# A modulation product moved from TensorE to VectorE inside a two-layer diffusion backbone

## What was changed

Layer 1's 24 modulation units and layer 0's last four are formed on VectorE. Their weights come transposed: output columns on the partitions, the 1,024 inputs along a row, two output tiles to a unit. The rows c_ctx and c are loaded to all partitions and put through Silu. For each tile one multiplication with a running sum gives a column; the first twelve of the 28 units need both rows (four instructions), the others one (two instructions). These units have one buffer of the ring for themselves, slot 3, and the feed-forward units the other three. A load into slot 3 waits until VectorE has consumed the unit before it (`dot_used`). The bias is added once for layer 0's four units and once for layer 1's. TensorE's `mod_unit` and `mod_turn` and VectorE's `mod_rows_1` and `mod_out_1` are gone, and `mod_pair`, `turn_pair`, `mod_rows` and `mod_out` run for ten pairs and not twelve.

```diff
+FF_UNITS = [(kind, b, 0) for b in range(FF_BLOCKS) for kind in ("w1", "w3")]
+FF_UNITS += [("w2", j, h) for j in range(4) for h in range(3)]
+DOTS = [("dot0", m, 0) for m in range(20, 24)] + [("dot1", m, 0) for m in range(24)]
+TWO_ROWS = 12
...
-        order += [("m0", 8 + 2 * g, 0), ("m0", 9 + 2 * g, 0)]
+        if g < 6:
+            order += [("m0", 8 + 2 * g, 0), ("m0", 9 + 2 * g, 0)]
...
-    for b in range(FF_BLOCKS):
-        order += [("w1", b, 0), ("mod", 2 * b, 0), ("w3", b, 0), ("mod", 2 * b + 1, 0)]
-    order += [("w2", 0, 0), ("mod", 22, 0), ("w2", 0, 1), ("mod", 23, 0), ("w2", 0, 2)]
-    order += [("w2", j, h) for j in range(1, 4) for h in range(3)]
+    for n, unit in enumerate(FF_UNITS):
+        order.append(unit)
+        if n != 1 and max(n - 1, 0) < len(DOTS):
+            order.append(DOTS[max(n - 1, 0)])
...
+DOT_SLOT = D_RAW - 1
+FF_FIRST = D_AT[("w1", 0, 0)]
+FF_LAST = D_AT[DOTS[-1]]
...
+        if unit == EARLY:
+            u = D_RAW
+        elif unit in DOTS:
+            u = DOT_SLOT
+        elif FF_FIRST <= n <= FF_LAST:
+            ring = (ring + 1) % D_RAW
+            if ring == DOT_SLOT:
+                ring = 0
+            u = ring
+        else:
+            ring = (ring + 1) % D_RAW
+            u = ring
...
+        crow = (at("crow0", place_of["area"] + 4 * 14848, 1024), at("crow1", place_of["cst"] + 4 * C_BAND, 1024))
+        dump = at("dot_dump", place_of["area"] + 4 * 13824, 1024)
...
             def load_dense(n):
                 if D_BEFORE[n] is not None:
-                    sp.wait_ge(S["d_used"], D_BEFORE[n] + 1)
+                    before = DENSE[D_BEFORE[n]]
+                    if before in DOTS:
+                        sp.wait_ge(S["dot_used"], DOT_AT[before] + 1)
+                    else:
+                        sp.wait_ge(S["d_used"], U_AT[before] + 1)
...
+            def dots(n):
+                kind, m, _ = DOTS[n]
+                l, at_ = (0, D_AT[DOTS[n]]) if kind == "dot0" else (1, D_AT[DOTS[n]])
+                if n == 0:
+                    dv.wait_ge(S["silu_c"], 2)
+                dv.wait_ge(d_in[DOT_SLOT], D_ARRIVED[at_])
+                for t in range(2):
+                    w = d_raw[DOT_SLOT][:, 1024 * t:1024 * t + 1024]
+                    for r in ((0, 1) if n < TWO_ROWS else (1,)):
+                        if r == 0 and n + t:
+                            dv.wait_ge(S["dot_dumped"], 2 * n + t)
+                        last = STT(w if r else dump[:], w, 1.0, crow[r][:], ALU.mult, ALU.mult,
+                                   accum_out=modT[:, l, 2 * m + t, r:r + 1])
+                        if r == 0:
+                            last.then_inc(S["dot_dumped"], 1)
+                last.then_inc(S["dot_used"], 1)
...
             for b in range(FF_BLOCKS):
                 dense_low(W0 + 10 + 2 * b)
-                if b:
-                    mod_out_1(2 * b - 1)
-                mod_rows_1(2 * b)
-                dv.wait_ge(S["d_used"], D_AT[("w3", b, 0)] + 1)
+                dots(2 * b)
+                if b == 2:
+                    dot_bias(4, 0, 40, 48)
+                dv.wait_ge(S["d_used"], U_AT[("w3", b, 0)] + 1)
                 for q in range(2):
                     dv.wait_ge(S["ff_sil"], 2 * b + q + 1)
                     TT(sil[q][:], sil[q][:], ps[2 + q][:], ALU.mult).then_inc(S["ff_mul"], 1)
                 dense_low(W0 + 11 + 2 * b)
-                mod_out_1(2 * b)
-                mod_rows_1(2 * b + 1)
                 for q in range(2):
                     n = 2 * b + q
                     dv.wait_ge(S["hidhi_done"], n + 1)
                     TT(hid_tile(FF_KT + n), sil[q][:], hid_tile(n).bitcast(F32), ALU.subtract).then_inc(S["hidlo_done"], 1)
+                dots(2 * b + 1)
+            dv.wait_ge(S["mod_done"], 11)
             for j in range(4):
                 for h in range(3):
                     if (j, h) != (3, 2):
                         dense_low(W0 + 32 + 3 * j + h)
-                    if j == 0:
-                        mod_out_1(21 + h)
-                        if h < 2:
-                            mod_rows_1(22 + h)
+                    if j < 2:
+                        dots(22 + 3 * j + h)
```

More of the change, by code:

```diff
@@ L110 @@
 D_AT = {x: n for n, x in enumerate(DENSE)}
-SPLITS = [x for x in DENSE if x[0] not in ("mod", "m0")]
+SPLITS = [x for x in DENSE if x[0] not in ("dot0", "dot1", "m0")]
 SP_AT = {x: n for n, x in enumerate(SPLITS)}
@@ L117 @@
 EARLY = ("x", 0, 0)
-MOD_PAIRS = [(p, 4 + p) for p in range(4)] + [(2 * p, 2 * p + 1) for p in range(4, 12)]
+MOD_PAIRS = [(p, 4 + p) for p in range(4)] + [(2 * p, 2 * p + 1) for p in range(4, 10)]
+U_AT = {x: n for n, x in enumerate([x for x in DENSE if x not in DOTS])}
+DOT_AT = {x: n for n, x in enumerate(DOTS)}
+DOT_SLOT = D_RAW - 1
+FF_FIRST = D_AT[("w1", 0, 0)]
+FF_LAST = D_AT[DOTS[-1]]
 def dense_places():
     slot, before, arrived = [], [], []
-    last, total, ring = [None] * (D_RAW + 1), [0] * (D_RAW + 1), 0
+    last, total, ring = [None] * (D_RAW + 1), [0] * (D_RAW + 1), -1
     for n, unit in enumerate(DENSE):
[L126 to L129, removed]
+        if unit == EARLY:
[10 more added lines that the diff above has]
+            u = ring
         total[u] += 16
@@ L253, in pack_dense @@
         else:
-            w = {"m0": i["w_mod"][0], "mod": i["w_mod"][1], "x": w_in[:, D_INNER:2 * D_INNER], "z": w_in[:, :D_INNER],
+            w = {"m0": i["w_mod"][0], "dot0": i["w_mod"][0], "dot1": i["w_mod"][1], "x": w_in[:, D_INNER:2 * D_INNER], "z": w_in[:, :D_INNER],
                  "wout": i["ssd_w_out"][0], "w1": i["ffn_w1"][0], "w3": i["ffn_w3"][0], "w2": i["ffn_w2"][0], "q": q,
@@ L261, in pack_dense @@
         t = tiled(w)
+        if kind in ("dot0", "dot1"):
+            t = tiled(w.T)
         out[n, :, :t.shape[1]] = t
@@ L282, in pack_experts, with backbone @@
     return out
-def backbone(nc, xt_in, vecs, wdt_in, bv_in, fw_in, dense, experts_w, consts, out):
+def backbone(nc, xt_in, vecs, wdt_in, bv_in, fw_in, cr_in, dense, experts_w, consts, out):
     es = ExitStack()
@@ L491, in backbone @@
         for n in """consts_in vecs_in x_in0 x_in1 x_in2 x_in3 wdt_in bv_in tri_in rowb_in reload_in spill_out
-            silu_c xres mrow_sb modt_ps mod_done alpha_done band_in wdt_hi wdt_lo
+            silu_c xres dot_used mrow_sb modt_ps mod_done alpha_done band_in wdt_hi wdt_lo
             n_sq n_sum n_rs n_rinv n_bc n_mul n_id n_top n_h n_low
@@ L499, in backbone @@
             q_pre q_rot q_t1 qkv_free q_out v_out
-            mask_r negs_op s_ps s_mx s_nm s_sk s_ske s_exp s_den s_rd s_pt s_ptc s_pv s_bc o_cp o_fp o_hi o_out at_y
+            mask_r dot_dumped s_ps s_mx s_nm s_sk s_ske s_exp s_den s_rd s_pt s_ptc s_pv s_bc o_cp o_fp o_hi o_out at_y
             lg_ps rt_op rt_act rk_ps h2_ps h2_sb h2_low flag_done
@@ L503, in backbone @@
             sc_ps macc_op whi_done wlo_done w_used
-            unit_in0 unit_in1 unit_in2 unit_in3 unit_in4 unit_in5 unit_in6 unit_in7 unit_in8 unit_in9 unit_in10
+            unit_in0 unit_in1 unit_in2 unit_in3 unit_in4 unit_in5 unit_in6 unit_in7 unit_in8 unit_in9
             yg_scaled yhi_done ylo_done fw_in xt_ps xt_sb fin_v fin_rms fin_o out_done""".split():
@@ L554, in _ @@
                     continue
-                if unit[0] == "m0" and 8 <= unit[1] < 23 and unit[1] % 2:
+                if unit[0] == "m0" and 8 <= unit[1] and unit[1] % 2:
                     load_rowb((unit[1] - 9) // 2)
+                if unit == ("z", 7, 0):
+                    load_rowb(6)
                 if unit == ("wout", 1, 0):
                     load_rowb(7)
-                    sp.wait_ge(S["d_used"], D_AT[("z", 7, 0)] + 1)
+                    sp.wait_ge(S["d_used"], U_AT[("z", 7, 0)] + 1)
                     sp.wait_ge(S["spill_out"], 64)
@@ L563, in _ @@
                                      .rearrange("p (k t) -> p k t", k=4)).then_inc(S["reload_in"], 16)
+                if unit == ("w3", 0, 0):
+                    sp.wait_ge(S["modt_ps"], 10)
+                    sp.wait_ge(S["xres"], 8)
+                    for r in range(2):
+                        sp.dma_start(crow[r][:], cr_in[:, 1024 * r:1024 * r + 1024]).then_inc(S["vecs_in"], 16)
                 if unit == ("q", 0, 0):
-                    sp.wait_ge(S["mod_done"], 36)
+                    sp.wait_ge(S["dot_used"], len(DOTS))
                     sp.dma_start(cst[:, C_BAND:C_IOTA], consts[:, C_BAND:C_IOTA]).then_inc(S["band_in"], 16)
@@ L576, in experts @@
                     if n == 4:
-                        sp.wait_ge(S["d_used"], len(DENSE))
+                        sp.wait_ge(S["d_used"], len(U_AT))
                     if n == RAW:
@@ L667, in thrice @@
                 return mm(o, w[1], v[0], start=False, stop=last)
[L669 to L689, removed]
             OUT_BANK = (0, 1, 2, 3, 4, 5, 0, 1)
@@ L727, in group_spread @@
                 pe.wait_ge(S["grinv_done"], g + 1)
-                pe.wait_ge(S["mod_done"], 5 + g)
```

(73 more changed lines are left out.)

## What the kernel has to compute

```python
for i in range(DEPTH):                       # 2 layers
    mod_x = (silu(c) @ w_mod[i] + b_mod[i]).reshape(-1, 6, 1024)       # one row
    mod_c = (silu(c_ctx[None]) @ w_mod[i] + b_mod[i]).reshape(1, 6, 1024)
    hx = modulate(rmsnorm(x, norm1_w[i]), mod_x[:, 0], mod_x[:, 1])    # and hc with mod_c
    yx, yc = mixer(hx, hc)                   # layer 0: SSD, layer 1: attention
    x = x + mod_x[:, 2] * yx                 # and the context rows with mod_c
    h = modulate(rmsnorm(x, norm2_w[i]), mod_x[:, 3], mod_x[:, 4])
    f = swiglu(h, w1, w3, w2)                # layer 0: dense, layer 1: 8 experts
    x = x + mod_x[:, 5] * f                  # and the context rows with mod_c
return rmsnorm(x, final_norm_w)
```

## Baseline

| what | before |
| --- | --- |
| median of 3 runs | 2162.73 us (2160.79 to 2167.47) |
| profiled execution: span | 2161.0 us |
| TensorE busy in the span | 2083.3 us (96%) |
| VectorE busy in the span | 1495.3 us (69%) |
| ScalarE busy in the span | 1209.1 us (56%) |
| TensorE, VectorE, ScalarE busy in 650 to 900 us | 250.0, 75.8, 54.7 of 250 us |
| DMA in 650 to 900 us | 43% of the engines' time, 153 GB/s |
| DMA in 1200 to 1300 us (experts' weights) | 95%, 365 GB/s |

### Profiler output for the unedited kernel

How to read it: one execution, slowest core, us unless ns; L and a number is a source line. 1 busy time by engine, 2 the same in 40 slices (tenths; PEclk the granted TensorE clock), 3 DMA queues, 4 the chain that set the end, 5 groups by cost and what they waited for, 6 DMA issues and landing times.

```text
span 2161.0 us, 26609 instructions
## 1 busy us (share of the span) xinstructions
PE 2083.3 (96%) x11126; PEld 1674.4 (77%) x11126; DVE 1495.3 (69%) x1437; ACT 1209.1 (56%) x1258; POOL 64.0 (3%) x20
## 2 busy tenths in 40 slices
PE   7999999899899999989988999999999999999997
PEld 4788888777677777868677888888888888888885
DVE  3788888853423333225658879888888988888896
ACT  4656656632422222224656677667667676677764
POOL 0111122100000000000000000000000000000000
PEclk9999999999999999999999999999999999999998
DMA  8234444522244444222235999899999999899992
GB/s 320 100 145 179 181 161 165 185 78 98 100 179 170 156 162 174 98 103 100 98 127 217 367 367 351 335 358 360 368 350 343 352 361 353 340 366 347 368 358 101
DMA packets 71776, 510.06 MB, mean 236 GB/s; under 512 B 7969, under 2 KB 8353, under 8 KB 10977
## 3 DMA queue, kind: packets, MB, share of 16 engines
q1 hardware_dynamic: 71568, 508.15, 62.1%
q10 hardware_dynamic: 80, 0.13, 0.0%
HBM read 504.97 MB, written 3.28 MB: 235 GB/s over the span
## 4 chain that ended last, share of the span: by engine, by line
PE 83%; DVE 9%; ACT 3%; issue 2%; DMA 2%; SPq 0%; DVEq 0%; ACTq 0%
PE ps L1120 15%; PE ps L1118 15%; PE ps L1119 14%; PE ps L665 10%; PE ps L667 10%; PE ps L666 10%; DMA d_raw<-in_dense 1%; DVE area L1870 1%; PE ps L784 1%; PE ps L1150 1%; PE ps L677 1%; DVE area L1921 1%; DVE d_lo L1728 1%; PE ps L1181 1%; PE ps L1101 1%
## 5 line engine op out<-in xcount | busy, mean ns | idle before, releaser
L2204 DVE TENSOR_TENSOR w_lo<-w_raw,w_hi 128x2048 fp32r<-128x2048 f32 x336 | 748.4, 2287 | 46.5 <-ACT w_hi L1601 46.5
L1601 ACT ACTIVATE w_hi<-w_raw 128x2048 fp32r<-128x2048 f32 x336 | 624.8, 1917 | 72.0 <-PE ps L1120 70.7
L1728 DVE TENSOR_TENSOR d_lo<-d_raw,d_hi 128x2048 fp32r<-128x2048 f32 (+1 forms) x76 | 171.8, 2261 | 295.8 <-ACT d_hi L1301 295.8
L1118 PE MATMUL ps<-w_hi,x_hi 128*128 128x512 f32 x896 | 357.7, 399 | 3.3 <-DVE x_lo L2265 3.3
L1120 PE MATMUL ps<-w_hi,x_lo 128*128 128x512 f32 x896 | 355.8, 397 | 0.0
L1119 PE MATMUL ps<-w_lo,x_hi 128*128 128x512 f32 x896 | 351.1, 392 | 0.0
L1301 ACT ACTIVATE d_hi<-d_raw 128x2048 fp32r<-128x2048 f32 (+1 forms) x76 | 143.8, 1893 | 363.5 <-DMA d_raw<-in_dense 225.8
L665 PE MATMUL ps<-h_top,d_hi 128*128 128x512 f32 (+1 forms) x816 | 326.4, 400 | 16.3 <-DVE h_low L1720 10.6
L667 PE MATMUL ps<-h_top,d_lo 128*128 128x512 f32 (+1 forms) x816 | 319.0, 391 | 0.0
L666 PE MATMUL ps<-h_low,d_hi 128*128 128x512 f32 (+1 forms) x816 | 314.5, 385 | 0.0
L665 PEld LDWEIGHTS ps<-h_top,d_hi 128*128 128x128 f32 x816 | 155.4, 190 | 59.6 <-issue 22.4
(11 more groups left out here) (299 smaller groups left out, 2485.4 us busy)
## 6 DMA issues: line engine op xcount, KB each, us to landing
w_raw<-in_experts SPq DMA_DIRECT2D x336, 1024.0 KB, 4.8
d_raw<-in_dense SPq DMA_DIRECT2D x120, 1024.0 KB, 5.9
area<-acum_rows SPq DMA_DIRECT2D x16, 1024.0 KB, 7.6
d_raw<-in_dense SPq DMA_DIRECT2D x4, 768.0 KB, 4.5
xT<-in_xt SPq DMA_DIRECT2D x4, 512.0 KB, 6.9
gate_rows<-area SPq DMA_DIRECT2D x4, 512.0 KB, 6.8
hT<-gate_rows SPq DMA_DIRECT2D x2, 1024.0 KB, 6.2
cst<-in_consts SPq DMA_DIRECT2D x2, 512.0 KB, 12.7
```

The source lines that it names most:

```text
L1118: mm(o, hi, w_hi[u % HIGH][:, a:a + 512], start=first, stop=False)
L1601: A(w_hi[n % HIGH][:], w_raw[n % RAW][:], ACT.Copy).then_inc(S["whi_done"], 1)
L1728: TT(d_lo[u][:, 0:w], d_raw[u][:, 0:w], d_hi[si % D_HIGH][:, 0:w].bitcast(F32), ALU.subtract)\
L2204: TT(w_lo[n % RAW][:], w_raw[n % RAW][:], w_hi[n % HIGH][:].bitcast(F32), ALU.subtract)\
```

## Timing with the edit

Slower: a run takes 3.8% more time than it did.

The changed kernel takes 2245.47 us (median of 4 runs, 2242.53 to 2246.97), against 2162.23 us for the kernel before, run beside it: a ratio of 1.0377, with a 95% interval of 1.0365 to 1.039. The profiled executions span 2243.7 and 2161.0 us.

The account below looks back on a forecast made before the run. TensorE bounds the feed-forward, but the tied loads form a loop of about 35 or 30 us a block; +48, +23 and +12 less 3 give about +80 us, or about +50 with more overlap: 2238 us predicted, 2205 to 2262.

Parts of the forecast that it names:

- TensorE bounds the stage: Feed-forward: TensorE runs without a gap, 250 of 250 us; 24 modulation units and four of layer 0's hold some 38 us.
- The loads no longer run ahead: Feed-forward loads: each waits for the split of its predecessor and the dots behind it, so three buffers no longer run ahead.
- 35 us a block with both rows: Feed-forward blocks with both rows: two loop turns take about 35 us against 25.4 now; five blocks cost 9.6 each, +48.
- the second load might overlap more with the first: Two loads together: more overlap makes the loop up to 3 us a block shorter, for about +50 us in total.
- 30 us a block with one row: Feed-forward blocks with one row: two loop turns take about 30 us; five blocks cost about 4.7 us each, +23.
- About 3 us for a unit of w2 beside the dots: Units of w2 beside dots: some 3 us more each, +12 us.
- The first two blocks come out even: First two feed-forward blocks: no change in time, as their units lie ready.
- Layer 0's two pairs give back 3 us: Layer 0: the two pairs of products taken from TensorE give back 3 us.
- The way to the other side: Feed-forward: the loads run ahead after all, TensorE stays full, kernel ends at 2125 us; chance of faster 0.08.

## Looking back

### Why the prediction was right

**The main cause.** The kernel got slower because, in the one in-order queue, each load of a feed-forward unit stood behind the load of a dot unit (a modulation unit that VectorE forms by running sums). That load waits until VectorE has used up the dot unit before, and VectorE does that only after splitting the feed-forward unit loaded last. Load, split and sums became a serial loop of 33.6 us a block of w1 and w3 (29.0 us with one row), where TensorE needs 22.3. With nothing changed but the place of the dot loads in that queue, one unit later, the kernel took 2128.8 us and not 2245.5; with the dot loads on GpSimd's queue it took 2130.3 us. From the last residual ahead of the feed-forward to the last one behind w2 the stage took 418.3 us before, 496.2 us with the change, 381.8 us with either cure: the tie of the loads cost 114.4 us, and the products taken from TensorE gave 36.5 us.

Step by step:

- *TensorE bounds the stage, and a modulation unit with its turn holds it for 1.44 us, some 35 us for 24 of them.* Right: with the loads free the stage is 36.5 us shorter than before.
- *The loads no longer run ahead.* Right: in 555 to 960 us the queue waited 383.4 us for the running sums, ScalarE 309.0 us for the loads, VectorE 213.1 us for ScalarE's high parts and TensorE 64.7 us for VectorE's low parts.
- *35 us a block with both rows, five blocks, +48 us.* Measured 33.8 us on the mean and +42.4 us. Two terms of a turn were too large. The landing of two loads was put at 7.6 us and took about 7.35: 7.0 us from the issue of the feed-forward unit and some 0.37 us for the dot unit's issue ahead of it. The four sums were put at 4.9 us and took 4.7, as one starts 1.15 us behind the other. Twice a block that is about 1 us, and the sum of 34.7 us had been rounded up. The high part (1.92 us) and the low part (2.2 us) held. That the second load might overlap more with the first, for a total of only some +50 us, did not come true.
- *30 us a block with one row, five of them, +23 us.* Measured 29.0 us and +18.1 us, too large by the same terms.
- *About 3 us for a unit of w2 beside the dots, +12 us.* Too small: +18.0 us. The sum counted four units. Five turns there, from the low part at 922.9 us to the one at 990.9, took 13.6 us each, and 9.9 us before, so five units cost 3.7 us each.
- *The first two blocks come out even.* Right: -0.5 us.
- *Layer 0's two pairs give back 3 us.* Wrong: nothing shows. In the profiled execution the SSD stage ended 4.7 us later than before; but of two kernels with the same work up to there the one with the dot loads on GpSimd's queue ended it at 542.7 us and the one with them a unit later at 548.3, so two executions of the stage differ by more than the term.

The sum, 48 + 23 + 12 - 3 = 80 us, met 82.7 us between the profiled spans, and the forecast of 2238 us, 5 us below that sum, came within 8 us of the 2245.5 measured. So close a meeting is luck: two terms too large made up for one too small and for the SSD stage. The mechanism, the serial loop, was right. The way to the other side, loads that run ahead and 2125 us, is what both cures made true, at 2130 and 2129 us.

The tempting reading of the changed profile is that VectorE is now too slow, as its sums stand in the chain. They are 79.7 us of the stage: with each sum cut to 32 of its 1,024 columns and the order of the loads kept, the stage took 416.5 us and not 496.2. But that is still far from the 381.8 us that the full sums reach once the loads are free. In the changed kernel VectorE was busy for 212.0 of 496.2 us.

The Trainium skill, "Trainium Kernel Development and Optimization", section "Key Constraints", says that DMAs from several engines share the same 16 DMA engines and that issuing from more than one saves only the sequencer's issue time. The traces agree in that the second queue moved the same bytes, 511.0 MB in either kernel. The measured gain was 115 us, where the 28 issues at 0.33 us each make about 9 us: what ended is that feed-forward loads stand behind the dot loads' semaphore waits.

### What to carry to other kernels

When a stream of loads for a second consumer joins an in-order queue, look at what each of its waits holds back behind it: place a load so that its wait is over, or the load behind it not yet needed, when the queue comes to it, or give it a queue of its own. Work moved off a full engine gives its whole gain only when the loop of load, split and release, counted once round with its semaphore waits, is shorter than that engine's time for the unit; an idle share of the engine that takes the work over does not show this. Then judge by the stage's marks in both traces, not by the terms: here errors of 5 to 8 us in several of them cancelled.

### What was not expected of the hardware

TensorE in the loop ran slower between its waits: from w1 of block 2 to w1 of block 7, ten units, it was busy for 129.5 us at a granted clock of 0.89, the mean of stretches at 1.2 and at 2.4 GHz, while ten units take 111.5 us at 1.00 (2.4 GHz) with the loads free (11.15 us from one low part to the next). The first matmul after a wait of 4.54 us took 0.79 us, against 0.49 us for the first matmul after a modulation unit before the change. It cost nothing here, since TensorE waited for the low parts in any case: it does not stand in the chain of 605 to 645 us.

The SSD stage varies between executions with the same work by 5.6 us (542.7 and 548.3 us to its last residual). In the slower one the granted clock was 0.83 in 26 to 46 us, in the other 1.00, and 3.4 us of the difference arose there. A gain of a few microseconds in it can't be read from one trace of each kernel.
